# Prompt attention with wide and narrow units in turns, and later key blocks copied by VectorE

## The edit

Units of blocks 8 to 4 are wide, those of 3 to 0 narrow. Within a pair the order is (8, e=0), (8, e=1), then for each e a wide and a narrow unit in turns: blocks 7 and 1, 6 and 2, 5 and 3, 4 and 0. Wide units own two banks for each e, narrow units one for each e (block 8 uses the narrow one too, for its 16 leading keys), products with the values have one bank and projections another one. Scores are made up to three units ahead, or as soon as the last unit in the same banks was turned. The copies out of PSUM are divided as before: ScalarE the first four key blocks, VectorE the later ones of wide units and the 16 leading keys, except for those of block 8, which go to ScalarE. Projections are nine jobs of one bank instead of five of up to two, and VectorE rotates half of a head at a time. Four small tables of the next stage (sample attention) are loaded during this stage instead of at the start of the next one.

```diff
-        ORDER = (8, 7, 6, 5, 4, 3, 2, 1, 0)
-        NB, SLOTS = len(ORDER), 3
-        FIRST = N_META
-        REST, Q0, Q1, KEYS, VALUES = range(5)
...
+        FIRST, NB, AHEAD = N_META, 9, 3
+
+
+        PAIR_UNITS = [(b, e) for bs in ((8,), (7, 1), (6, 2), (5, 3), (4, 0)) for e in range(2) for b in bs]
+        N, U = len(PAIR_UNITS), len(PAIR_UNITS) * PAIRS
+        BLOCKS = [b for b, e in PAIR_UNITS if e]
+        WIDE, NARROW = range(2)
+
+        JOBS = [("rest", 0, 0)] + [("q", e, half) for e in range(2) for half in range(2)] + [("k", 0, 0), ("k", 0, 1), ("v", 0, 0), ("v", 0, 1)]
+        NJ = len(JOBS)
+        JOB_AT = dict(zip((0, 1, 2, 3, 4, 6, 8, 10, 12), range(NJ)))
+        ROTATE_AT = {s + 1: n for s, n in JOB_AT.items() if JOBS[n][0] in ("rest", "q")}
+        FIRST_BANKS = (7, 0, 1, 2, 3, 4, 5, 6, 7)
+
+        def unit(u):
+
+            p, i = divmod(u, N)
+            b, e = PAIR_UNITS[i]
+            return p, b, e, (P if b else N_META)
+
+        def kind(b):
+            return WIDE if b >= 4 else NARROW
+
+        def slots(u):
+
+            _, b, e, _ = unit(u)
+            return {(WIDE, e), (NARROW, e)} if b == 8 else {(kind(b), e)}
+
+        def before(u):
+
+            return max((v for v in range(u) if slots(u) & slots(v)), default=-1)
+
+        STEP_OF = []
+        for u in range(U):
+            STEP_OF.append(max(u - AHEAD, before(u), STEP_OF[-1] if u else -1))
...
-        def two_banks(s):
-
-            bank = 2 * (s % SLOTS)
-            return ps[:, bank:bank + 2, :].rearrange("p a b -> p (a b)")
-
-        def meta_bank(s, b, e):
+        def own_banks(b, e):
+
+            if kind(b) == WIDE:
+                return ps[:, 2 * e:2 * e + 2, :].rearrange("p a b -> p (a b)")
+            return ps[:, 4 + e, :]
+
+        def meta_place(b, e):
 
             if b == 8:
-                return 2 * ((s - 1 if e else s + 1) % SLOTS) + e, 0
-            return 2 * (s % SLOTS) + b // 4, P * (b % 4)
-
-        def meta_scores(s, b, e, n):
-            bank, at = meta_bank(s, b, e)
-            return ps[0:n, bank, at:at + N_META]
-
-        def meta_turned(s, b, e, n):
-            bank, at = meta_bank(s, b, e)
-            return ps[0:N_META, bank, at:at + n]
+                return ps[:, 4 + e, 0:P]
+            return own_banks(b, e)[:, P * b:P * b + P]
+
+        def out_place():
+            return ps[:, 6, 0:P]
...
-            E, PT = sb("E", [P, SLOTS, 8 * P + N_META]), sb("PT", [P, 4, NB, P])
+            rows = [sb("E_wide", [P, 2, 8 * P + N_META]), sb("E_narrow", [P, 2, 3 * P + N_META])]
+            turned = [sb("PT_wide", [P, 2, NB, P]), sb("PT_narrow", [P, 2, 4, P])]
             ident_r, causal_r = sb("ident", [P, P], F32R), sb("causal", [P, P], F32R)
-            mx, sums = sb("mx", [P, SLOTS, 2]), sb("sums", [P, SLOTS, 2])
-            nm, rs = sb("nm", [P, SLOTS]), sb("rs", [P, SLOTS])
+            mx, sums = sb("mx", [P, 4, 2]), sb("sums", [P, 4, 2])
+            nm, rs = sb("nm", [P, 4]), sb("rs", [P, 4])
...
+                    for to, of in zip(tables, ("table", "w_ukT", "w_uv", "new_mask")):
+                        sp.dma_start(to, io[of]).then_inc(self.counter("sa_in").sem, 16)
...
-                    def scores(s):
-
-                        p, b, e, u, _, n = unit(s)
-                        slot_free(s)
-                        if b == 8 and e == 0:
-                            slot_free(s + 1)
+                    def scores(u):
+
+                        p, b, e, n = unit(u)
+                        if before(u) >= 0:
+                            pe.wait_ge(g["flip"].sem, g["flip"].at(before(u) + 1))
+                            pe.wait_ge(g["flip_v"].sem, g["flip_v"].at(flips_v(before(u))))
                         if u == 0:
                             pe.wait_ge(g["kpe_done"].sem, g["kpe_done"].at(2))
                             pe.wait_ge(g["masks"].sem, g["masks"].at(1))
-                        if b == ORDER[0]:
-                            pe.wait_ge(g["q_rot"].sem, g["q_rot"].at(2 * p + e + 1))
-                            pe.wait_ge(g["proj_out"].sem, g["proj_out"].at(5 * p + 5))
-                        q, keys = QT[0:96, p % 2, e, queries(b)], KT[:, p % 2, e, :]
-                        before = P * (b - 1)
-                        for at in range(0, before, 512):
-                            c = min(512, before - at)
-                            mm(two_banks(s)[0:n, at:at + c], q, keys[:, FIRST + at:FIRST + at + c], start=True, stop=True)
+                        if u % N == 0:
+                            pe.wait_ge(g["q_rot"].sem, g["q_rot"].at(5 * p + 5))
+                            pe.wait_ge(g["proj_out"].sem, g["proj_out"].at(NJ * p + NJ))
...
-                    first_product(0)
-                    first_product(1)
-                    for s in range(len(jobs) + 1):
-                        if is_unit(s):
+                    for n in range(NJ):
+                        project(0, n)
+                    for u in range(U):
+                        if STEP_OF[u] < 0:
+                            scores(u)
+                    for s in range(U + 1):
+                        if s < U:
                             turn(s)
-                        first_product(s + 2)
-                        if s in block_end:
-                            values(*block_end[s])
+                        if ended(s - 1):
+                            values(*ended(s - 1))
+                        for u in range(U):
+                            if STEP_OF[u] == s:
+                                scores(u)
+                        if s // N + 1 < PAIRS and s % N in JOB_AT:
+                            project(s // N + 1, JOB_AT[s % N])
...
-                    for s in range(len(jobs) + 1):
-                        if is_unit(s):
+                    for n in range(5, NJ):
+                        evacuate(0, n)
+                    queries_left(0)
+                    exp(0)
+                    exp(1)
+                    for s in range(U + 1):
+                        if s < U:
                             flip(s)
-                        first_look(s + 2)
-                        if s in block_end:
-                            out(*block_end[s])
+                        if s + 2 < U:
+                            exp(s + 2)
+                        if ended(s - 1):
+                            out(*ended(s - 1))
+                        if s // N + 1 < PAIRS:
+                            if s % N in JOB_AT:
+                                evacuate(s // N + 1, JOB_AT[s % N])
+                            if s % N == 3:
+                                queries_left(s // N + 1)
...
-                    def rotate(p, e):
-
-                        buf = p % 2
-                        dve.wait_ge(g["proj_out"].sem, g["proj_out"].at(5 * p + Q0 + e + 1))
-                        tt(rot[64:96, :], QT[96:128, buf, e, :], rope[96:128, 1, :], ALU.mult)
-                        link(tt(QT[64:96, buf, e, :], QT[64:96, buf, e, :], rope[64:96, 0, :], ALU.mult))
-                        tt(QT[64:96, buf, e, :], QT[64:96, buf, e, :], rot[64:96, :], ALU.add).then_inc(g["q_rot"].sem, 1)
-                        dve.wait_ge(g["q_rot"].sem, g["q_rot"].at(2 * p + e + 1))
-
-                    def neg_max(s):
-
-                        p, b, e, u, _, n = unit(s)
-                        slot = s % SLOTS
-                        dve.wait_ge(g["scores"].sem, g["scores"].at(u + 1))
-                        cols = P * b + (N_META if b < 8 else 0)
-                        end = nc.vector.tensor_reduce(mx[0:n, slot, 0:1], two_banks(s)[0:n, 0:cols], AX.X, ALU.max)
-                        if b == 8:
-                            link(nc.vector.tensor_reduce(mx[0:n, slot, 1:2], meta_scores(s, b, e, n), AX.X, ALU.max))
-                            end = tt(mx[0:n, slot, 0:1], mx[0:n, slot, 0:1], mx[0:n, slot, 1:2], ALU.max)
-                        link(end)
-                        nc.vector.tensor_scalar(nm[0:n, slot:slot + 1], mx[0:n, slot, 0:1], -SM_SCALE, None, ALU.mult).then_inc(g["neg_max"].sem, 1)
-
-                    def normalise(s):
-
-                        p, b, e, u, _, n = unit(s)
-                        slot = s % SLOTS
-                        dve.wait_ge(g["exp_done"].sem, g["exp_done"].at(u + 1))
-                        if b == 8:
-                            link(tt(sums[0:n, slot, 0:1], sums[0:n, slot, 0:1], sums[0:n, slot, 1:2], ALU.add))
-                        link(nc.vector.reciprocal(rs[0:n, slot:slot + 1], sums[0:n, slot, 0:1]))
-                        row = E[0:n, slot, 0:P * b + N_META]
-                        nc.vector.tensor_scalar(row, row, rs[0:n, slot:slot + 1], None, ALU.mult).then_inc(g["probs"].sem, 1)
-
-                    def flip(s):
-
-                        p, b, e, u, k, n = unit(s)
-                        if b < 4:
+                    def rotate(p, n):
+
+                        what, e, half = JOBS[n]
```

(181 more changed lines are left out.)

136 lines of the change are left out of this document (38 added, 98 removed).

## What the kernel has to compute

```python
def mla_attend_prompt(q_lat, q_pe, c_kv, k_pe):
    ...
    def block(args):
        ql, qp, i = args
        q_pos = i * Q_BLOCK + jnp.arange(Q_BLOCK)
        s = jnp.einsum('bqhr,bkr->bhqk', ql, c_kv) + jnp.einsum('bqhp,bkp->bhqk', qp, k_pe)
        s = jnp.where(key_pos[None, :] <= q_pos[:, None], s.astype(jnp.float32) * SM_SCALE, -jnp.inf)
        p = jax.nn.softmax(s, axis=-1).astype(c_kv.dtype)
        return jnp.einsum('bhqk,bkr->bqhr', p, c_kv)
    ...
```

## The kernel as it stood

| | before |
|---|---|
| time, median of 3 runs | 3112.11 us (3108.12 to 3114.02) |
| the profiled execution's span | 3102.2 us |
| TensorE matmul busy over the span | 2842.1 us (92%) |
| VectorE busy | 1513.3 us (49%) |
| ScalarE busy | 971.9 us (31%) |
| GpSimd busy | 338.3 us (11%) |

### Its profile

How to read it: one execution, slowest core, us unless ns; L and a number is a source line. 1 busy time by engine, 2 the same in 40 slices (tenths; PEclk the granted TensorE clock), 3 DMA queues, 4 the chain that set the end, 5 groups by cost and what they waited for, 6 DMA issues and landing times.

```text
span 3102.2 us, 64547 instructions
## 1 busy us (share of the span) xinstructions
PE 2842.1 (92%) x28069; PEld 2535.1 (82%) x28069; DVE 1513.3 (49%) x2648; ACT 971.9 (31%) x1790; POOL 338.3 (11%) x370
## 2 busy tenths in 40 slices
PE   8997888897887879899999999988989999999998
PEld 7997676665565656567999999978889999999997
DVE  3555455453444544214544444676655654445655
ACT  3102334322333443223322222334342232223333
POOL 1122222210000034100000000112111010000000
PEclk9998887767888889899999999999999999999999
DMA  3011000001000067411111111322231731112333
GB/s 127 35 48 38 4 4 4 4 4 53 9 9 1 1 199 224 155 47 55 62 69 68 62 69 68 105 92 102 103 88 66 51 76 62 68 68 96 129 130 138
DMA packets 92763, 216.72 MB, mean 70 GB/s; under 512 B 26881, under 2 KB 49826, under 8 KB 91714
## 3 DMA queue, kind: packets, MB, share of 16 engines
q1 hardware_dynamic: 86338, 193.71, 19.9%
q0 software_dynamic: 6144, 18.88, 1.9%
HBM read 205.11 MB, written 7.45 MB: 69 GB/s over the span
## 4 chain that ended last, share of the span: by engine, by line
PE 48%; DVE 5%; ACT 2%; issue 1%; DMA 1%; POOL 0%; ACTq 0%; DVEq 0%; POOLq 0%
PE ps L222 43%; PE ps L2305 4%; ACT ds_split L2350 2%; DVE ds_split L2497 1%; DMA ds_raw<-w_mlp_dram 1%; DVE ds_y L2509 1%; PE ps L2249 1%; DVE ds_x L2518 1%; ACT ds_rl L2462 1%; DVE ds_rl L2660 1%; PE ps L2239 1%; PE ps L2229 0%; DVE ds_h L2531 0%; DVE ds_wa L2570 0%; DVE ds_y L2666 0%
## 5 line engine op out<-in xcount | busy, mean ns | idle before, releaser
L222 PE MATMUL ps<-ds_u,ds_split 128*128 128x358 f32 (+1 forms) x4608 | 781.9, 330 | 30.8 <-DVE ds_y L2666 14.1
L222 PEld LDWEIGHTS ps<-ds_u,ds_split 128*128 128x128 f32 x4608 | 763.1, 191 | 42.3 <-issue 21.1
L222 PE MATMUL ps<-ds_h,ds_split 128*128 128x358 f32 (+1 forms) x4608 | 774.9, 328 | 9.4 <-DVE ds_y L2666 6.1
L222 PEld LDWEIGHTS ps<-ds_h,ds_split 128*128 128x128 f32 x4608 | 758.1, 189 | 18.6 <-DVE ds_split L2497 11.9
L2350 ACT CAST ds_split<-ds_raw 128x1024 fp32r<-128x1024 f32 x256 | 268.1, 1047 | 590.5 <-PE ps L222 568.3
L2497 DVE TENSOR_TENSOR ds_split<-ds_raw,ds_split 128x1024 fp32r<-128x1024 f32 x256 | 315.2, 1231 | 144.0 <-ACT ds_split L2350 144.0
L2666 DVE TENSOR_TENSOR ds_y<-ds_y,ps 128x358 f32<-128x358 f32 (+1 forms) x336 | 171.8, 524 | 234.2 <-PE ps L222 232.8
L222 PE MATMUL ps<-h,in_split 128*128 128x358 f32 (+1 forms) x1440 | 240.8, 328 | 14.7 <-DVE h L395 14.7
L2462 ACT ACTIVATE ds_rl<-ds_rl 128x358 f32<-128x358 f32 (+1 forms) x192 | 96.5, 503 | 498.2 <-DVE ds_rl L2660 498.2
L222 PEld LDWEIGHTS ps<-h,in_split 128*128 128x128 f32 x1440 | 236.5, 189 | 16.4 <-issue 12.7
L2660 DVE SCALAR_TENSOR_TENSOR ds_rl<-ps,ds_rstd 128x358 f32<-128x358 f32 (+1 forms) x192 | 101.5, 529 | 262.5 <-PE ps L222 255.5
(11 more groups left out here) (356 smaller groups left out, 3238.2 us busy)
## 6 DMA issues: line engine op xcount, KB each, us to landing
ds_raw<-w_mlp_dram SPq DMA_DIRECT2D x256, 512.0 KB, 3.4
sa_C<-pool_dram SPq DMA_DIRECT2D x128, 144.0 KB, 3.0
sa_C<-pool_dram POOLq DMA_DIRECT2D x128, 144.0 KB, 3.0
in_raw<-w_in_dram SPq DMA_DIRECT2D x20, 512.0 KB, 3.5
ds_x<-xc_dram SPq DMA_DIRECT2D x1, 4288.0 KB, 18.0
ds_wout<-w_out_dram SPq DMA_DIRECT2D x8, 512.0 KB, 7.5
z<-xc_dram SPq DMA_DIRECT2D x2, 1432.0 KB, 11.0
y_dram<-ds_x SPq DMA_DIRECT2D x2, 1432.0 KB, 9.7
```

Source lines behind the costliest of these rows:

```text
L222: last = self.nc.tensor.matmul(out, w[:, a, k, m], rhs[:, b, rk, at:at + c], start=(start and n == 0), stop=(stop and n == 2))
```

## A guess before measuring

TensorE was taken to set the pace of the prompt attention; 31 us of idle time, 10 of clock and 6 for tables sum to 47 of 3112 us, giving 3065 us, with 3030 to 3096 in 8 of 10 cases.

## Timing with the edit

Run time went down by 1.6%.

The changed kernel takes 3063.38 us (median, 3061.78 to 3063.64) beside 3112.88 us for the kernel before in the same comparison. The ratio is 0.9844, with a 95% interval of 0.9832 to 0.9856: 1.6% faster. The profiled span fell from 3102.2 to 3060.1 us. Over the whole kernel TensorE is busy 2839.3 us instead of 2842.1, VectorE 1514.9 instead of 1513.3, ScalarE 975.5 instead of 971.9: the work is the same, and what went is waiting, and matmuls at a low clock. Part of the title names no change: VectorE copied the later key blocks of wide units before, too, and only the copies of block 8's 16 leading keys moved, to ScalarE.

The account below looks back on a forecast made before the run.

Parts of the forecast that it names:

- The idle time saved: Prompt attention, from the first turned probabilities on: 31 of TensorE's 56 us of idle time are saved.
- The clock's share: Prompt attention: fewer long gaps raise the mean clock from 0.85 to 0.88 to 0.89, cutting TensorE's 282.8 us by about 10.
- The tables of the next stage: Start of the sample attention: loading its tables earlier removes most of TensorE's 6.8 us wait, counted as 6 us.
- the one on the rotations: Prompt attention: VectorE's rotations are halved, so no long run of them stands before a copy; no size of its own.
- What remains: Head of each of four pairs: block 7's scores wait for block 8 copies; about 6 us a pair, 25 in all.
- The rival: Prompt attention: 3 us gaps at the widest units, three a pair, keep the clock low; 3125 us, slower given 0.08.

## Afterwards

### Why the prediction was right, and where its reasons were not

The forecast was 3065 us, 47 us faster; the kernel took 3063.4 us, 49.5 us faster. TensorE sets the pace of the prompt attention, and the main cause of the gain is that wide and narrow units in turns, each kind with PSUM banks of its own, keep four units in flight: scores are made three units ahead, into banks whose contents were copied out a step earlier. TensorE's idle time in the stage fell from 62.5 to 32.25 us, and the stage from 371.8 to 329.2 us. The three terms of the sum, 31 us of waiting, 10 of clock and 6 for the tables of the next stage, measure 30.3, 12.3 and 6.1 by the traces, 48.7 together. The two profiled executions lie 42.1 us apart, since the rest of the changed kernel's took 6.6 us longer; that of the kernel before, 3102.2 us, was shorter than every timed one (3108.1 at least). So the terms are known to a few us, and the close sum is in part luck.

- The idle time saved was put at 31 of the 56 us from the first turned probabilities on. There it measured 28.5, and 30.3 over the whole stage. Turns that wait for normalised rows went from 25.4 to 5.8 us, scores that wait for VectorE's copies from 27.6 to 4.9 us; with ScalarE's copies counted, scores gained 18.0 us (32.5 to 14.5), and 7.0 us of waits for the one bank of the products with the values are new. The prediction called the old gaps 2 to 3 us long; the six longest for copies were about 3.6 us and the longest for rows 4.5. The runs divide the gain. With the scores only two units ahead, all else as changed, the waits for rows are back at 20.5 us, those for copies stay at 3.8, idle time is 46.5 us and the stage 350.2: of the 30.3 us, 14.3 belong to the third unit of look-ahead and 16.0 to the rest of the change. With the old block order on the new banks the stage takes 423.5 us and the kernel 1.2% more than before the change, since a score then needs banks that were turned a moment ago.
- The clock's share was put at 10 us for a mean of 0.88 to 0.89 instead of 0.85, the low end of what these figures give (9.6 to 12.7). Over the whole stage the same 1920 matmuls took 12.3 us less, at 0.87 instead of 0.84; from the first turn on the mean is 0.88. The direction was read rightly from the gaps after which eight turns take 1.97 instead of 1.09 us. The Trainium skill, in "TensorE: Matmul & The Clock Gate", section "Part 1: The HAM clock gate", says that the clock depends on how busy the array has been; the traces agree in that the run with the old block order, which has the most idle time (83.2 us), has the lowest clock (0.79) and needs 340.3 us for the same matmuls that take 296.9 with 32.25 us idle.
- The tables of the next stage were put at 6 us. TensorE's wait at that border went from 6.76 to 0.68 us, and it is 6.82 us again with the tables loaded late. The times of that run (0.9851 of the kernel before, 0.9815 to 0.9887) are too spread to show 6 us.
- The step that failed is the one on the rotations. The prediction said that, halved, no long run of VectorE's rotations stands before a copy any more, and counted this among the reasons. It was true of the old order: with half-head rotations alone put into the kernel before, its waits for VectorE's copies fell from 27.6 to 16.9 us and its stage from 371.8 to 364.1. But in the changed kernel both halves joined again cost nothing that can be seen (330.7 us beside 329.2, 30.3 us idle beside 32.25). Behind the head of a pair a score waits for copies of the unit four earlier, so VectorE has a step of slack; that this slack is what covers the rotation, halved or not, follows from the order of the waits and was not tested by itself. So the 21.5 us for which the old order waited behind whole-head rotations went by the new order and its banks. The Trainium skill, in "PSUM — Partial Sum Buffer", section "Engine vs sequencer instructions", calls VectorE's queue strictly first in, first out; the kernel before shows it, where copies of 0.56 and 0.27 us queued behind 3.9 us of rotation held up TensorE for 3.49 us.
- What remains was put at 6 us at the head of a pair, 25 in all, for scores of block 7 that wait for copies of block 8 rows turned in the same step. 27.75 us remain from the first turned probabilities on, but these waits are only 8.4 of them (4.9 and 3.5), so the size came right by luck. At one border of two pairs the gaps come to 7.2 us, of which that wait is 2.1 (1.24 and 0.88). The rest was not foreseen: 2.49 us in which the product for the 16 leading tokens waits for its one PSUM bank, 2.0 us (0.66 and 1.36) in which the next pair's first scores wait for the last narrow copies, and 0.57 us in which a product with the values waits for a copy.
- The rival, that gaps of 3 us at the widest units would end it at 3125 us, did not come about in the change. The old block order on the new banks does something like it, and ends beyond it, at 3156 us.

Not settled: how much the new order would gain in the three rotating slots of two banks that the kernel had, since it was only run with banks of its own; what the division of the projections into nine one-bank jobs adds, and the move of block 8's 16 leading keys from VectorE to ScalarE, as no run put either back; and the 14.3 us of the third unit of look-ahead are read from one trace, while the times put its loss at some 9 us of kernel time.

### What to carry to other kernels

Where several engines pass a tile on in a chain, count the tiles in flight and ask which buffer the next one needs: if it was just left, its emptying lies on the path, whatever the engines' shares of busy time. Large and small tiles in turns can fit more of them into the same buffers than a ring of equal slots, and a small tile's work then covers a large one's chain; an order and a division of buffers belong together, and putting the old order back on the new buffers cost 94 us of the stage here. When waits fall, add the clock to the sum: here 12 us came with 30.

### What was not expected of the hardware

The matmuls had more to lose than thought. With the old block order on the new banks the stage has 51.0 us more idle time than in the changed kernel, and the same matmuls took 43.4 us more, at a mean granted clock of 0.79 instead of 0.87, though no single wait of TensorE in it was longer than 3.35 us. By an estimate from the two clocks some 30 us of the 43.4 go with the clock; where the rest comes from is open.

A product of four tiny matmuls (0.40 us) waited 2.49 us for its bank. ScalarE held the copy that frees it behind an exponential of another unit, as its timeline in the changed kernel shows:

```profile
833.57 0.27 ACT L1603 ACTIVATE pa_E_wide<-ps,pa_nm 128x16 f32<-128x16 f32 x1 [4.05 <-DVE pa_nm L1690]
...
833.83 1.10 ACT L1606 ACTIVATE pa_E_wide<-ps,pa_nm 128x1024 f32<-128x1024 f32 x1
...
834.92 0.26 ACT L1614 COPY z<-ps 128x128 f32<-128x128 f32 x1
```

The exponential itself had waited 4.05 us for a maximum, and the copy behind it waited as well, though the product that it copies had ended at 828.2 us.

Between profiled executions the end of the stage ahead of the prompt attention, whose code is the same in all, moved between 720.4 and 728.4 us. This is as much as the smaller effects here, so traces are compared by the stage's own length.
